# Sliding-window softmax four heads at a time, its results used one step later; output weights loaded during attention and split last tile first; a 127-row copy cut in two

**Trace summary.** The page is one execution under the profiler, slowest core; times in us unless marked ns, Lnnn a source line. Parts: engine busy times, 40 slices in busy tenths (PEclk is TensorE's granted clock), DMA queues, the critical chain, the costliest instruction groups (busy, mean ns, idle before and its releaser), DMA issues.

```text
span 1166.1 us, 16555 instructions; the slowest of 8 cores (1152.8 to 1166.1 us)
## 1 busy us (share of the span) xinstructions
PE 1018.0 (87%) x6755; PEld 872.7 (75%) x6755; DVE 616.9 (53%) x1167; ACT 359.7 (31%) x657; POOL 189.1 (16%) x287
## 2 busy tenths in 40 slices
PE   2799999999998096878769998699999699999897
PEld 2378998789995094666548877398889478999897
DVE  3744222364611065867695562699979942136521
ACT  3343232425422066777432242300000234010001
POOL 1000000000000053830060000028883000000000
PEclk9899999999998587999969999699999788999999
DMA  9644232222320200000280019143037400789930
GB/s 299 225 155 171 73 109 69 95 98 94 107 57 17 54 7 1 1 1 1 73 256 1 1 56 310 72 153 137 1 132 270 154 1 1 261 286 340 343 130 19
DMA packets 24818, 134.97 MB, mean 116 GB/s; under 512 B 4040, under 2 KB 5911, under 8 KB 19495
## 3 DMA queue, kind: packets, MB, share of 16 engines
q1 hardware_dynamic: 24231, 133.37, 33.1%
q10 hardware_dynamic: 288, 0.54, 0.1%
q0 software_dynamic: 224, 0.01, 0.1%
HBM read 131.80 MB, written 0.52 MB: 113 GB/s over the span
## 4 chain that ended last, share of the span: by engine, by line
PE 29%; DVE 14%; DMA 5%; issue 2%; ACT 1%; SPq 0%; DVEq 0%; ACTq 0%
PE ps L1566 8%; PE ps L1753 7%; DVE relu_dots L2251 4%; PE ps L1989 3%; DMA weight_ring<-in_up 3%; PE ps L1892 3%; DMA own_rope_tables<-in_own_rope 2%; DVE conv_T L2322 2%; PE ps L1963 2%; DVE conv_sums L2322 2%; PE ps L1766 1%; PE ps L1924 1%; PE ps L1940 1%; PE ps L1783 1%; DVE y_high L112 1%
## 5 line engine op out<-in xcount | busy, mean ns | idle before, releaser
L553 DVE TENSOR_TENSOR w_in_low<-w_in_ring,w_in_high 128x1024 fp32r<-128x1024 f32 (+2 forms) x52 | 61.0, 1186 | 156.3 <-ACT w_in_high L439 155.9
L360 PE MATMUL ps<-w_in_high,h_split 128*128 128x256 f32 x576 | 125.5, 286 | 0.0
L360 PEld LDWEIGHTS ps<-w_in_high,h_split 128*128 128x128 f32 x576 | 98.0, 194 | 0.1
L365 PE MATMUL ps<-h_split,w_in_high 128*128 128x512 f32 (+2 forms) x336 | 96.2, 394 | 1.6 <-DVE h_split L546 1.6
L1753 PE MATMUL ps<-own_h_T,weight_ring 128*128 128x130 f32 (+1 forms) x704 | 90.1, 292 | 4.2 <-DVE own_h_T L2170 4.2
L1753 PEld LDWEIGHTS ps<-own_h_T,weight_ring 128*128 128x128 f32 x704 | 89.1, 197 | 6.1 <-DVE own_h_T L2170 4.5
L1753 PE MATMUL ps<-h_T,weight_ring 128*128 128x130 f32 x640 | 74.1, 278 | 5.0 <-DMA weight_ring<-in_up 5.0
L1753 PEld LDWEIGHTS ps<-h_T,weight_ring 128*128 128x128 f32 x640 | 73.6, 194 | 5.5 <-issue 5.5
L439 ACT CAST w_in_high<-w_in_ring 128x1024 fp32r<-128x1024 f32 (+2 forms) x52 | 52.8, 1019 | 79.0 <-DMA w_in_ring<-in_w_in 79.0
L365 PEld LDWEIGHTS ps<-h_split,w_in_high 128*128 128x128 f32 (+2 forms) x336 | 61.0, 182 | 18.2 <-issue 2.0
L360 PE MATMUL ps<-w_in_low,h_split 128*128 128x256 f32 x192 | 55.1, 287 | 0.0
(11 more groups left out here) (428 smaller groups left out, 2101.1 us busy)
## 6 DMA issues: line engine op xcount, KB each, us to landing
weight_ring<-in_win SPq DMA_DIRECT2D x12, 2048.0 KB, 8.6
w_in_ring<-in_w_in SPq DMA_DIRECT2D x44, 512.0 KB, 4.1
weight_ring<-in_up SPq DMA_DIRECT2D x11, 2048.0 KB, 12.6
down_side<-in_down SPq DMA_DIRECT2D x10, 704.0 KB, 13.7
w_mod_shift_scale<-in_w_mod SPq DMA_DIRECT2D x3, 2048.0 KB, 22.3
weight_ring<-in_down SPq DMA_DIRECT2D x3, 1408.0 KB, 9.4
w_mod_gate<-in_w_mod SPq DMA_DIRECT2D x4, 1024.0 KB, 7.0
w_out<-in_w_out SPq DMA_DIRECT2D x2, 2048.0 KB, 11.2
```

Of the source, the lines that this page charges most:

```text
L360: mm = nc.tensor.matmul(ps[:, b + i // 2, WIDE * (i % 2):WIDE * (i % 2 + 1)], h[:, k, P * i:P * (i + 1)], w, start=start, stop=stop)
L365: mm = nc.tensor.matmul(ps[0:width, b + g, :], w[:, first:first + width], h[:, k, :], start=start, stop=stop)
L553: nc.vector.tensor_tensor(w_tile(w_parts_in[1], v, k0, k1), w_tile(w_ring, v, k0, k1), w_tile(w_parts_in[0], v, k0, k1).bitcast(F32), ALU. ...
```

**Starting point.**

| stretch of the span, us | what runs | PE busy | DVE busy | ACT busy | GpSimd busy | PE clock | DMA share |
|---|---|---|---|---|---|---|---|
| 377.00 to 387.00 | recurrent cell, first chunk | 0.00 | 0.09 | 0.00 | 0.00 | 0.57 | 0.07 |
| 395.00 to 420.00 | recurrent cell | 13.18 | 6.92 | 5.56 | 12.34 | 0.58 | 0.23 |
| 420.00 to 440.00 | recurrent cell | 18.53 | 14.93 | 14.41 | 6.19 | 1.00 | 0.00 |
| 476.00 to 500.00 | attention | 19.53 | 18.63 | 17.85 | 16.75 | 1.00 | 0.00 |
| 522.00 to 544.36 | attention | 18.51 | 14.55 | 17.19 | 1.22 | 1.00 | 0.00 |
| 557.72 to 576.20 | attention, last steps | 15.40 | 10.59 | 11.00 | 0.81 | 1.00 | 0.01 |
| 576.20 to 600.33 | output stage, splits | 9.86 | 22.49 | 7.77 | 16.22 | 0.65 | 0.95 |
| 600.33 to 692.52 | output stage, products | 92.19 | 55.78 | 22.73 | 4.19 | 0.98 | 0.09 |

**Reference program.**

```python
def hybrid_layer(x, c_act, ...):                     # 1024 tokens, width 1024, float32
    mod = c_act @ w_mod + b_mod
    shift, scale, gate = jnp.split(mod, 3, axis=-1)
    h = rmsnorm(x, g_pre) * (1.0 + scale[:, None]) + shift[:, None]
    proj = h @ w_in
    ...
    y_m = mlstm_branch(...) * jax.nn.silu(mz)        # 4 heads of 96, recurrent cell
    y_a = swa_branch(aq, ak, av, a_sinks) * jax.nn.silu(az)   # 6 heads of 64, window 128, sinks
    y_s = stickbreak_branch(sq, sk, sv) * jax.nn.silu(sz)     # 4 heads of 64, causal
    y = jnp.concatenate([y_m, y_a, y_s], axis=-1) @ w_out
    return x + gate[:, None] * rmsnorm(y, g_post)

# swa_branch: block of 128 queries against the block before it and its own
scores = jnp.einsum('bnqkgd,bnskd->bnkgqs', qb, kk) * (A_DH ** -0.5)
scores = jnp.where(valid, scores + alibi, -jnp.inf)
probs = jax.nn.softmax(jnp.concatenate([scores, sink], axis=-1), axis=-1)[..., :-1]
# stickbreak_branch: with z = q k / 8 and strict = (key < query)
log_keep = jnp.where(strict, jax.nn.log_sigmoid(-z), 0.0)
suffix = lax.cumsum(log_keep, axis=-1, reverse=True) - log_keep
a = jnp.where(strict, jnp.exp(jax.nn.log_sigmoid(z) + suffix), 0.0)
# first_block is this layer once; second_block is a second layer, which the diff leaves as it is
```

**Patch.** The sliding-window part scores both pairs of heads of a step into one set of banks, adds the biases and takes the maxima for four heads in one instruction each, and hands the exponentials, transposes and outputs on one step later each; probabilities and their transposes get four buffers. The query scale moves into the projection's copies. The mask now comes between tanh and keep; for the last four steps keep moves from ScalarE to VectorE. The output weights are loaded into memory that attention has done with (upper half of the tiles after its last sliding-window scores, lower half after its last sliding-window transposes); they are split from the last tile down, low parts alternately on GpSimd and VectorE; rows are transposed between the first products. In the cell stage the skip rows are loaded first, the shifted copy is cut into 112 and 15 rows, and its first use moves from chunk 0 to chunk 2.

```diff
...
-                        nc.scalar.copy(aq[:, 0, rows], ps[:, b + 1, :]).then_inc(unit_free[v % 4], 1)
+                        nc.scalar.mul(aq[:, 0, rows], ps[:, b + 1, :], AD ** -0.5).then_inc(unit_free[v % 4], 1)
...
-                                                SD ** -0.5 if kind == "sk" else 1.0)
+                                                1.0 if kind == "sq" else SD ** -0.5)
...
-                sp.dma_start(dv[1:P, :, :], avsv[0:P - 1, :, P:P + SW]).then_inc(dv_in, 16)
+                sp.dma_start(skip_rows[:, :], a["m_skip"].to_broadcast([P, MW])).then_inc(skip_in, 16)
+                for t0, t1 in ((0, 112), (112, P - 1)):
+                    sp.dma_start(dv[t0 + 1:t1 + 1, :, :], avsv[t0:t1, :, P:P + SW]).then_inc(dv_in, 16)
                 sp.dma_start(dv[0:1, 1:TT, :], avsv[P - 1:P, 0:TT - 1, P:P + SW]).then_inc(dv_in, 16)
-                sp.dma_start(skip_rows[:, :], a["m_skip"].to_broadcast([P, MW])).then_inc(skip_in, 16)
...
-                    if c < TT // 2:
-                        if c == 0:
-                            pool.wait_ge(dv_in, 32)
+                    if 2 <= c < 2 + TT // 2:
+                        if c == 2:
+                            pool.wait_ge(dv_in, 48)
                             pool.wait_ge(dv_ready, 1)
-                        two = slice(2 * c, 2 * c + 2)
+                        two = slice(2 * c - 4, 2 * c - 2)
                         nc.gpsimd.tensor_tensor(dv[:, two, :], dv[:, two, :], avsv[:, two, P:P + SW], ALU.subtract).then_inc(dv_ready, 1)
...
+        w_out_raw = at("w_out_raw", 39440, KT, D)
+        wout_in = sems("wout_in", 2)
...
-        pT = at("swa_probs_T", 20992, 2, 4, P)
-        sc = at("swa_scores", 39440, PAIRS, 2, ROW)
-        probs = at("swa_probs", 30208, 2, 2, ROW)
+        pT = [at(f"swa_probs_T{i}", f, 4, P) for i, f in enumerate((20992, 21504, 25088, 25600))]
+        sc = at("swa_scores", 39440, 2, 2, 2, ROW)
+        probs = [at(f"swa_probs{i}", f, 2, ROW) for i, f in enumerate((30208, 30728, 41496, 42016))]
...
+        LATE_KEEP = NM // 2
...
+            score_sets += [("stick", g) for g, _, _ in score_chunks(i)] + ([("swa", i)] if swa_pair(i) else [])
...
+                rows = a["w_out"][0].rearrange("(k p) n -> p k n", p=P)
+                sp.wait_ge(swa_qk, 2 * NM)
+                sp.dma_start(w_out_raw[:, 4:KT, :], rows[:, 4:KT]).then_inc(wout_in[1], 16)
+                sp.wait_ge(turn_full, turn_of["swa", NM - 1] + 1)
+                sp.dma_start(w_out_raw[:, 0:4, :], rows[:, 0:4]).then_inc(wout_in[0], 16)
...
-                    pool.wait_ge(st_keep, u + 1)
-                    nc.gpsimd.affine_select(own, own, [[0, 2], [-1, P]], ALU.is_gt, 1.0, 0, 1).then_inc(st_mask, 1)
+                    pool.wait_ge(st_tanh, score_chunks(u)[-1][0] + 1)
+                    nc.gpsimd.affine_select(own, own, [[0, 2], [-1, P]], ALU.is_gt, -1.0, 0, 1).then_inc(st_mask, 1)
...
+                def swa_scores(i):
+                    scores_read("swa", i)
+                    for m in swa_pair(i):
+                        n, j = m // PAIRS, m % PAIRS
+                        lo = P * (n - 1) if n else 0
+                        for e in range(2):
+                            rows = slice(64 * e, 64 * e + 64)
+                            own = 0 if (2 * j + e) // 3 == e else 1
+                            nc.tensor.matmul(scores_of("swa", i)[:, e, 256 * (m % 2) + P * key_blocks(n)[0]:256 * (m % 2 + 1)],
+                                             aq[rows, j, P * n:P * (n + 1)], ak[rows, own, lo:P * (n + 1)],
+                                             start=True, stop=True).then_inc(swa_qk, 1)
...
-                    pair = swa_pair(i)
-                    if pair:
-                        swa_scores(pair[0])
+                    if swa_pair(i):
+                        swa_scores(i)
                     if 2 <= i < NP + 2:
                         stick_transposes(i - 2)
-                    for m in swa_pair(i - 1):
+                    for m in swa_pair(i - 2):
                         swa_transposes(m)
-                    for m in swa_pair(i - 2):
+                    for m in swa_pair(i - 3):
                         swa_outputs(m)
-                    if pair:
-                        swa_scores(pair[1])
                     if i >= 3:
                         stick_outputs(i - 3)
...
-                    act.wait_ge(st_tanh, g + 1)
+                    act.wait_ge(st_mask, u + 1)
...
+                    if i < 2:
+                        late_squares(TT - 2 + i)
+                    before = swa_pair(i - 1)
+                    if before:
+                        swa_exps(before[0])
                     if 2 <= i:
                         copy_products(i - 2)
-                    if i < NP:
+                    if before:
+                        swa_exps(before[1])
+                    for m in swa_pair(i - 2):
+                        copy_probs(m)
+                    if i < LATE_KEEP:
                         keeps(i)
-                    for m in swa_pair(i - 1):
-                        copy_probs(m)
-                    if i < 2:
-                        late_squares(TT - 2 + i)
-                    for m in swa_pair(i):
-                        swa_exps(m)
...
+                def swa_maxima(i):
+                    pair = swa_pair(i)
+                    if i >= 2:
+                        dve.wait_ge(swa_exp, 2 * (i - 1))
+                    nc.vector.tensor_copy(sc[:, i % 2, :, :, 2 * P], two_heads(sink.rearrange("p (e j) -> p j e", e=2), i)).then_inc(d_vec, 1)
+                    made = scores_of("swa", i).rearrange("p e (u k) -> p u e k", u=2)
+                    slopes = alibi[:, :, :].rearrange("p (e j) k -> p j e k", e=2)
+                    dve.wait_ge(swa_qk, 4 * (i + 1))
+                    if alike(i):
+                        lo = P * key_blocks(pair[0] // PAIRS)[0]
+                        nc.vector.tensor_tensor(sc[:, i % 2, :, :, lo:2 * P], made[:, :, :, lo:], two_heads(slopes, i)[:, :, :, lo:],
+                                                ALU.add).then_inc(swa_bias, 2)
+                    else:
+                        for m in pair:
+                            lo = P * key_blocks(m // PAIRS)[0]
+                            nc.vector.tensor_tensor(sc[:, i % 2, m % 2, :, lo:2 * P], made[:, m % 2, :, lo:], slopes[:, m % PAIRS, :, lo:],
+                                                    ALU.add).then_inc(swa_bias, 1)
+                    dve.wait_ge(d_vec, c.up())
+                    dve.wait_ge(swa_bias, 2 * (i + 1))
+                    if alike(i):
+                        slot = pair[0] % SLOTS_A
+                        nc.vector.tensor_reduce(nmax[:, slot:slot + 2, :], sc[:, i % 2, :, :, lo:], AX.X, ALU.max, negate=True).then_inc(swa_nmax, 2)
+                    else:
+                        for m in pair:
+                            nc.vector.tensor_reduce(nmax[:, m % SLOTS_A, :], sc[:, i % 2, m % 2, :, P * key_blocks(m // PAIRS)[0]:], AX.X, ALU.max,
+                                                    negate=True).then_inc(swa_nmax, 1)
+
+                def late_keeps(u):
+                    x = keep[:, u % 2, :, 0:P * (u // 2 + 1)]
+                    dve.wait_ge(st_mask, u + 1)
+                    nc.vector.tensor_scalar(x, x, -0.5, 0.5, ALU.mult, ALU.add).then_inc(st_keep_late, 1)
 
                 def product(u, e):
                     w = P * (u // 2 + 1)
-                    dve.wait_ge(st_mask, u + 1)
+                    if u < LATE_KEEP:
+                        dve.wait_ge(st_keep, u + 1)
+                    else:
+                        dve.wait_ge(st_keep_late, u - LATE_KEEP + 1)
...
-                    if swa_pair(i - 3):
-                        swa_results(swa_pair(i - 3))
-                    pair = swa_pair(i)
-                    if pair:
-                        swa_maxima(pair[0])
+                    if swa_pair(i - 4):
+                        swa_results(swa_pair(i - 4))
+                    if swa_pair(i):
+                        swa_maxima(i)
                     if 1 <= i <= NP:
+                        if i - 1 >= LATE_KEEP:
+                            late_keeps(i - 1)
                         product(i - 1, 0)
-                    if pair:
-                        swa_maxima(pair[1])
-                    if 1 <= i <= NP:
                         product(i - 1, 1)
...
-            for half in range(2):
-                k = slice(KT // 2 * half, KT // 2 * (half + 1))
-                sp.dma_start(w_out[:, k, :], a["w_out"][0].rearrange("(k p) n -> p k n", p=P)[:, k]).then_inc(wout_in[half], 16)
-            sp.dma_start(post[:, :], a["g_post"].to_broadcast([P, D])).then_inc(post_in, 16)
-            sp.dma_start(stream[:, 0:TT, :], a["x"][0].rearrange("(i p) n -> p i n", p=P)).then_inc(xr_in, 16)
+            x_rows = a["x"][0].rearrange("(i p) n -> p i n", p=P)
```

(152 more changed lines are left out.)

26 lines of the change are left out of this document (5 added, 21 removed).

**Estimate beforehand.** The prediction counted TensorE's waits in the cell, attention and output stages as the time to be saved: 30 + 3 + 5 + 12 = 50 us, so 1127 us, range 1110 to 1143.

**Outcome.** New time over old: 0.9586, so faster.

The changed kernel took 1127.76 us median of 4 runs (1126.86 to 1129.69), the kernel before 1177.61 us beside it (1174.08 to 1179.48): ratio 0.9586, 95% interval 0.9554 to 0.9617.

A forecast was written before the change was run, and what follows sets the result against it.

The forecast's parts named there:

- 30 us for the wait: Cell stage: TensorE's 30.41 us wait for GpSimd's first weighted keys was to go, the whole 30 us.
- 3 us for the clock: Cell stage: 3 us more, because TensorE no longer restarts at the 0.58 clock of that stretch.
- Attention, forecast 5 us: Attention: TensorE is busy 18.51 of 22.36 us, so only gaps can go; net gain 5 us.
- the step of slack: Attention: removes some waits of a ring where scores, maxima, exponentials and transposes follow each other inside one step.
- what is given back at the end: Attention's end: VectorE's late keeps give part of the gain back; no separate size, net 5 us.
- The output stage, forecast 12 us: Output stage: load hidden, low parts still hold the first row tile, some 5 us of transposes move among products; net 12 us.
- the end of the first row tile at 18 us: Output stage: the first row tile ends near 18 us instead of near 36.
- the 15 us forecast: Output stage: low parts, four on GpSimd at 2.4 us and four on VectorE at about 1.2 us, taking turns, about 15 us.

**Why the prediction came true.**

The time, 1127.76 us, lies on the forecast 1127 us, and the ranking of the terms held. That it lies so close is in part luck: the stages gained 45.5 us where 50 us were forecast, one term was near and two were too large.

**The main cause is the copy of 127 rows.** In the kernel before it moved 1016 KB at a DMA share of 0.07, one engine of sixteen, and 23 GB/s. The next DMA of the queue, one row of 7 KB, stood 41.19 us in its issue; the skip rows came behind it, GpSimd could not weight the first keys, and TensorE stood 30.41 us. With only the cut in 112 and 15 rows put into the kernel before, the first keys were weighted 10 us after the copy was issued and 10 us before TensorE used them, the cell stage fell from 87.7 to 50.6 us, and the kernel took 1136.25 us, ratio 0.9674. With the skip rows moved ahead of the uncut copy, and nothing else, it took 1175.11 us, ratio 1.0001. The Trainium skill, "DMA: Bandwidth & Descriptors", section "Why a DMA increments its semaphore by 16 and not by 1", says that a copy goes to as many engines as the largest number up to 16 that divides the slowest dimension of both its sides, so that 127 partitions go to one. The trace agrees: the DMA share was 0.07 with 127 rows, and full (1.04 in the profile) from 358 to 360 us with 112 and 15 (changed kernel, core 1).

The forecast of 30 us for the wait and 3 us for the clock was 2 us short of the cell stage's 35.1 us. Its mechanism, the shifted copy on one engine with the skip rows behind it, held, but one reading in it was wrong: the 41.19 us were put down to the shifted copy's own issue, which lasted 0.85 us. They are the issue of the 7 KB DMA behind it. The sum does not change by that, as the wait was taken from TensorE's row.

**An estimate that failed beside it**, made after the result: with the skip rows alone moved ahead, TensorE was expected to wait 10 us less. It waited 28.06 us instead of 30.41 us. I had taken the end of the 41 us issue for the landing of the shifted values; they came 6.8 us later. In the kernel before the skip rows came 7.5 us after that issue, so little was won by having them first.

**Attention, forecast 5 us, brought 3.3 us** as a median of the cores, 1.4 us on core 1, the slowest before (131.7 to 130.3 us). The size is uncertain, as the old attention varies: 130.4 us on a core at a mean clock of 0.96 and 138.4 us on one at 0.89, in the same execution of the kernel before. VectorE's wait for scores did fall, from 26.7 us in 18 waits to 11.6 us in 9. As four heads are now taken at a time there are half as many waits, and no run separates this from the step of slack that the forecast named. The step that missed is the size of what is given back at the end: from the scores of step 14 to the end of the stage the kernel before needed 24.5 us, the changed one 27.2 us. 1.2 us of that is keep on VectorE between its products (with keep back on ScalarE attention took 128.8 us instead of 130.0 us); the rest goes with step 14, now 7.8 us instead of 6.1 us, in which TensorE has 1.90 us of sliding-window outputs that had been done by then before.

**The output stage, forecast 12 us, brought 7.1 us** as a median, 9.8 us on core 1. The load is hidden as forecast, and the gain hangs on it: with the weights loaded at the stage's start again, the changed kernel's stage took 117.8 us instead of 106.6 us. The step that failed is the end of the first row tile at 18 us: it ended at 24.1 us (36.9 us before). The low parts did take about the 15 us forecast, ending 15.0 us into the stage, in turns on the two engines: 2.7 us each on VectorE, 3.2 us on GpSimd. But VectorE's splits of the second tile's rows stand behind its four low parts, and TensorE's transposes wait for them (2.75 us, then 0.89 us). After that idle time the granted clock was 0.51, the 1.2 GHz level, for some 5 us, and two products took 1.05 us instead of 0.63 us. The Trainium skill, "SBUF — State Buffer", section "SBUF: two separate sides", calls the port that VectorE and GpSimd share an exclusive lock. The trace of the kernel before agrees: its 128x256 low splits with both inputs in SBUF took 0.43 us alone and 2.45 us beside GpSimd's, about one of GpSimd's 2.43 us parts.

**Why the sum still fits.** The measured stage gains, 35.1 + 3.3 + 7.1, are 45.5 us, and the second layer took 6.7 us more in the changed kernel's profiled execution, at clocks of 0.86 (core 0) to 0.96 (core 7) in its feed-forward part: 38.8 us, close to the 40.7 us between the two profiled executions (1167.9 and 1127.2 us). The medians differ by 49.9 us because the kernel before had usually taken some 10 us more than in its profiled execution. In 19 further runs of it, taken with later kernels, the median was 1174.43 us and the lowest 1168.39 us. The second layer's 6.7 us aren't an effect of the change that I could show: with the cell stage's edits alone in the kernel before, and in the changed kernel with keep back on ScalarE or with the weights loaded late, it took 469.2 to 469.6 us. What lowers a pair's clock stays open. So does how much of the attention and output gains reaches the whole time: with the cut alone the kernel took 1136.25 us and with everything 1127.76 us, but with attention and output stage changed and the cell stage as before it took 1173.4 us, ratio 0.9982 to the kernel before.

**What to carry to other kernels.**

When a DMA's issue lasts tens of microseconds at a share near one sixteenth, look at the copy issued before it, and at that copy's first dimension before its place in the queue. Here 127 rows cut in 112 and 15 were enough. Match the issue's line with the code first: two DMAs of one tensor have the same name in the profile. A reordering that only puts the wait's victim ahead moved the wait to the next user of the same copy. Work handed on a step later was paid at the end of the loop, where nothing hid it; and a load is worth hiding when the stage's first product stands behind it, which the wait ahead of that product shows.

**What the runs showed of the hardware that was not expected.**

- Behind a copy of 1016 KB on one engine, itself issued in 0.85 us, the issue of the next DMA, of 7 KB, lasted 41.2 us. With the skip rows ahead of both, the data were there 6.8 us after that issue ended. Behind the same rows as 896 KB and 120 KB, issued in 1.8 us together, it lasted 1.6 to 2.1 us.
- The old attention's length goes with its clock: on two cores of one execution of the kernel before it took 130.4 us at a mean of 0.96 and 138.4 us at 0.89. The same two ends appear without the cell stage's wait (130.4 us at 0.96 and 138.6 us at 0.88 with the cell stage's edits alone). The new attention took 129.5 to 130.3 us on every core of the changed kernel, with and without that wait in the cell stage, at 0.92 to 0.94; with the weights loaded late one core took 132.7 us at 0.90. What keeps it steady was not tried.
- In whole-kernel times of eight cores, a pair of cores at 0.92 instead of 0.94 to 0.95 costs some 15 to 20 us, more than most of the edits here. Such a pair can stand at a clock of 0.81 while two other cores of its die have 1.00: with the cell stage's edits alone, cores 6 and 7 from 240 to 320 us, beside cores 4 and 5. What lowers a pair's clock stays open.
